# Seven-product feed-forward layers: a new order of ScalarE's and VectorE's work at the turn from products to down projection

### What is the reference?

```python
def swiglu(x, w_gate, w_up, w_down):
    return (jax.nn.silu(x @ w_gate) * (x @ w_up)) @ w_down

x = x + FFN_RES * swiglu(rms_norm(x, P['ffn_norm1'][layer]), P['ffn1_w_gate'][layer],
                         P['ffn1_w_up'][layer], P['ffn1_w_down'][layer])
```

### What was edited?

In a pair: ScalarE makes tile 2's high part directly behind its silu, and silu 3 directly behind the second down piece's high part; the next pair's first high parts come behind them. VectorE leaves out tile 2's low part inside the tile, does tile 3 up to the norm factor directly behind tile 2's product, and makes tile 2's low part then. The next pair's four first sums stand behind the additions q = 4, 7, 10 and 13. Pair 1 is written out, the loop's body is pairs 2 and 3, four rounds, and pair 10 follows. At the beginning of an FFN the first operands' high parts stand earlier in ScalarE's order, the first sums earlier in VectorE's, and the low parts of t3 and n4 are made within pair 1.

```diff
@@ act_pair @@
         act_silu(act, i, it, pair, 2)
+        act_prod(act, i, it, pair, 2)
         split_hi(act, u0 + 1, 2, it)
+        act_silu(act, i, it, pair, 3)
         after(0)
         after(1)
-        act_prod(act, i, it, pair, 2)
-        act_silu(act, i, it, pair, 3)
         after(2)
         after(3)
         act_prod(act, i, it, pair, 3)
@@ act_ffn @@
+        if i == 0:
+            for j in range(3):
+                o(j)
         act_gate_up(act, i, 0)
         if i == 2:
             split_hi(act, u0 + 1, 2)
+        if i:
+            for j in range(3):
+                o(j)
         act_base(act, i)
-        for j in range(3):
-            o(j)
         act_turn(act, i, "t1")
         act_gate_up(act, i, 1)
-        act_turn(act, i, "t2")
         for j in range(3, 6):
             o(j)
+        act_turn(act, i, "t2")
         act_turn(act, i, "t3")
         act_turn(act, i, "n4")
+        act_pair(act, i, None, 1)
         with act.Fori(0, FFN_LOOPS - 1) as it:
             for cc in range(2):
-                act_pair(act, i, it, 1 + cc)
-        act_pair(act, i, None, PAIRS - 2)
+                act_pair(act, i, it, 2 + cc)
         act_pair(act, i, None, PAIRS - 1, False)
@@ dve_product gets low=True; with low=False it leaves out dve_prod_lo; dve_tile @@
-            dve_product(dve, i, it, pair, c, c % 2, (2 * pair + f) % 4, h)
+            dve_product(dve, i, it, pair, c, c % 2, (2 * pair + f) % 4, h, c < 2)
@@ dve_ffn @@
+        def firsts():
+            for m in range(2):
+                for kind in ("s3", "s1"):
+                    sum_first(dve, i, None, 1, m, kind)
         turn_first(dve, i)
         dve_scaled(dve, i, 1, 0)
         dve_whole(dve, i, 1, 0)
+        if i:
+            firsts()
         turn_second(dve, i)
         dve_scaled(dve, i, 1, 1)
+        if i == 0:
+            firsts()
         dve_whole(dve, i, 1, 1)
         for k in range(QUARTER):
             turn_lo(dve, i, "t2", k)
-        for m in range(2):
-            for kind in ("s3", "s1"):
-                sum_first(dve, i, None, 1, m, kind)
-        for name in ("t3", "n4"):
-            for k in range(QUARTER):
-                turn_lo(dve, i, name, k)

         def pair_step(it, pair, follows):
             for m in range(2):
                 sum_second(dve, i, it, pair, m)
+            if pair == 1:
+                for k in range(QUARTER):
+                    turn_lo(dve, i, "t3", k)
             for m in range(2):
                 sum_fourth(dve, i, it, pair, m)
+            if pair == 1:
+                for k in range(QUARTER):
+                    turn_lo(dve, i, "n4", k)
             for c in range(3):
                 dve_tile(dve, i, it, pair, c)
-            if follows:
-                for kind in ("s3", "s1"):
-                    sum_first(dve, i, it, pair + 1, 0, kind)
             dve_tile(dve, i, it, pair, 3)
+            dve_prod_lo(dve, i, it, pair, 2, 0, (2 * pair + 1) % 4, 0)
@@ in the loop over the 16 additions @@
-                if follows and q in (8, 11):
-                    sum_first(dve, i, it, pair + 1, 1, {8: "s3", 11: "s1"}[q])
+                if follows and q in (4, 7, 10, 13):
+                    n = (q - 4) // 3
+                    sum_first(dve, i, it, pair + 1, n // 2, ("s3", "s1")[n % 2])
+        pair_step(None, 1, True)
         with dve.Fori(0, FFN_LOOPS - 1) as it:
             for cc in range(2):
-                pair_step(it, 1 + cc, True)
-        pair_step(None, PAIRS - 2, True)
+                pair_step(it, 2 + cc, True)
         pair_step(None, PAIRS - 1, False)
```

More of the change, by code:

```diff
@@ L894, in pool_ffn @@
             operand_lo(pool, i, None, 1, j)
+        pool_pair(pool, i, None, 1)
         with pool.Fori(0, FFN_LOOPS - 1) as it:
             for cc in range(2):
-                pool_pair(pool, i, it, 1 + cc)
-        pool_pair(pool, i, None, PAIRS - 2)
+                pool_pair(pool, i, it, 2 + cc)
         pool_pair(pool, i, None, PAIRS - 1, False)
@@ L947, in dve_unmixed, with dve_product @@
             nc.vector.tensor_tensor(t, source, rstd[:, half(h)], ALU.mult).then_inc((gate_out, up_out)[m], 1)
-    def dve_product(dve, i, it, pair, c, slot, fs, h):
+    def dve_product(dve, i, it, pair, c, slot, fs, h, low=True):
         n = at(it, 8, PRODS * i + 4 * pair + c + 1)
@@ L953, in dve_product @@
         nc.vector.tensor_tensor(ut[:, slot, :], gt[:, slot, :], ut[:, slot, :], ALU.mult).then_inc(prod_done, 1)
-        dve_prod_lo(dve, i, it, pair, c, slot, fs, h)
+        if low:
+            dve_prod_lo(dve, i, it, pair, c, slot, fs, h)
     def dve_prod_lo(dve, i, it, pair, c, slot, fs, h):
```

### Where does the old version spend its time?

One profiled execution on the slowest core, in us unless ns is written; L12 is line 12 of the kernel. 1 busy time (PEld: TensorE's weight loads), 2 busy tenths in 40 slices (PEclk: granted clock), 3 DMA queues, 4 the chain that ended last, 5 costly groups with the idle time before them and its releaser, 6 DMA issues.

```text
span 2740.4 us, 45039 instructions
## 1 busy us (share of the span) xinstructions
PE 2424.3 (88%) x15488; PEld 2294.0 (84%) x15488; DVE 1678.5 (61%) x3066; ACT 1044.6 (38%) x2225; POOL 1261.9 (46%) x992
## 2 busy tenths in 40 slices
PE   6889898999999979898989798989899988989887
PEld 6889898987667879898989798989886878989886
DVE  7665656755364575656566756565655486666566
ACT  5333333432264333233335333333346343333333
POOL 1545455543122345454545454545455235555543
PEclk9999999999999989999999899999999999999998
DMA  3212122344241212121222121212323102121211
GB/s 119 79 60 77 61 70 68 96 163 147 87 145 62 62 47 82 57 77 61 77 77 81 47 77 61 77 61 73 104 97 105 43 31 93 46 92 46 91 47 54
DMA packets 72763, 212.20 MB, mean 77 GB/s; under 512 B 7696, under 2 KB 22064, under 8 KB 71760
## 3 DMA queue, kind: packets, MB, share of 16 engines
q1 hardware_dynamic: 72656, 210.86, 22.9%
HBM read 192.53 MB, written 18.30 MB: 77 GB/s over the span
## 4 chain that ended last, share of the span: by engine, by line
issue 35%; PE 29%; POOL 20%; DVE 9%; ACT 3%; DMA 2%; SPq 1%; POOLq 0%; DVEq 0%; ACTq 0%
POOL wa L454 15%; PE psb L492 4%; PE psb L493 4%; PE psb L494 4%; POOL wb L415 4%; PE psa L492 3%; PE psa L493 3%; PE psa L494 3%; DMA raw<-in_w 1%; PE psb L1393 1%; PE psa L1529 1%; DVE split L613 1%; PE psa L1362 1%; PE psb L1548 1%; PE psb L1536 1%
## 5 line engine op out<-in xcount | busy, mean ns | idle before, releaser
L454 POOL TENSOR_TENSOR wa<-raw,wa 128x512 fp32r<-128x512 f32 x480 | 660.1, 1393 | 636.1 <-ACT wa L449 634.7
L492 PE MATMUL psb<-acts,wb 128*128 128x320 f32 x1440 | 486.3, 338 | 203.5 <-DVE xs L1010 203.4
L492 PE MATMUL psa<-split,wa 128*128 128x320 f32 (+1 forms) x1440 | 454.9, 316 | 50.3 <-DVE work L926 25.6
L492 PEld LDWEIGHTS psb<-acts,wb 128*128 128x128 f32 x1440 | 300.1, 208 | 217.9 <-DVE xs L1010 217.6
L1010 DVE SCALAR_TENSOR_TENSOR xs<-psb,xs 128x320 f32<-128x320 f32 x720 | 342.9, 485 | 219.9 <-PE psb L494 219.9
L493 PE MATMUL psb<-acts,wb 128*128 128x320 f32 x1440 | 475.2, 330 | 0.0
L494 PE MATMUL psb<-acts,wb 128*128 128x320 f32 x1440 | 473.6, 329 | 0.0
L449 ACT ACTIVATE wa<-raw 128x512 fp32r<-128x512 f32 x480 | 290.8, 622 | 420.9 <-DVE raw L468 334.5
L493 PE MATMUL psa<-split,wa 128*128 128x320 f32 (+1 forms) x1424 | 445.8, 313 | 0.0
L494 PE MATMUL psa<-split,wa 128*128 128x320 f32 (+1 forms) x1424 | 445.5, 313 | 0.0
L415 POOL TENSOR_TENSOR wb<-raw,wb 128x1024 fp32r<-128x1024 f32 (+1 forms) x99 | 234.7, 2371 | 413.7 <-ACT wb L407 386.3
(11 more groups left out here) (269 smaller groups left out, 4879.4 us busy)
## 6 DMA issues: line engine op xcount, KB each, us to landing
raw<-in_w SPq DMA_DIRECT2D x310, 512.0 KB, 4.2
park<-xs SPq DMA_DIRECT2D x2, 2560.0 KB, 8.1
work<-in_c_latT SPq DMA_DIRECT2D x8, 512.0 KB, 3.8
work<-in_c_lat SPq DMA_DIRECT2D x8, 512.0 KB, 3.7
xs<-park SPq DMA_DIRECT2D x1, 2560.0 KB, 12.7
xs<-park SPq DMA_DIRECT2D x2, 1280.0 KB, 5.6
y_out<-xs SPq DMA_DIRECT2D x8, 320.0 KB, 3.4
work<-v_park SPq DMA_DIRECT2D x8, 256.0 KB, 2.9
```

Of the source, the lines that this page charges most:

```text
L454: nc.gpsimd.tensor_tensor(ring_lo[:, r, :], operand(i, pair, KINDS[j // 2], j % 2), ring_hi[:, r, :].bitcast(F32), ALU.subtract).then_inc( ...
L492: nc.tensor.matmul(ps, w[0], xx[1], start=first, stop=False, skip_group_check=more)
```

### How long did it take before?

| | us |
|---|---|
| median of three runs | 2753.3 (2748.0 to 2754.15) |
| the profiled execution, its own time | 2742.31 |
| its span, first to last instruction | 2740.4 |
| TensorE matmul busy in the span | 2424.3 (88%) |
| VectorE busy | 1678.5 (61%) |
| GpSimd busy | 1261.9 (46%) |
| ScalarE busy | 1044.6 (38%) |
| mean granted TensorE clock | 0.944 of full speed |

### What did the forecast say?

TensorE, 88% busy, bounds the kernel and loses 7.7 us a stage behind the products. Gains of 235.8 us (36 stages) and 3.7 (pair 10) take 2742.3 to 2502.8; plus 11.0 makes 2514 us, range 2480 to 2620.

### Faster or slower?

Run time went down by 8.3%.

The changed kernel takes 2524.9 us (median of four runs, 2518.05 to 2533.48) against 2753.7; the ratio is 0.9175 with a 95% interval of 0.9143 to 0.9206. The forecast was 2514 in a range of 2480 to 2620. Its profiled execution took 2527.0 us, with a span of 2525.1: 215.3 less than before, where the sum said 239.5.

A forecast was written before the change was run, and what follows sets the result against it.

The forecast's parts named there:

- the sum: Whole kernel: 235.8 us gained in 36 stages and 3.7 in the last pairs, profiled execution from 2742.3 to 2502.8 us.
- parts 1, 2, 3 and 6: Turn to the down projection: fifth output's stall gone, 1.15 us at the sixth, full clock; a stage takes 39.87 us.
- part 3: VectorE and GpSimd block each other; tile 2's low part starts 0.07 us before GpSimd's, leaving a 1.15 us stall.
- the rival: At the turn GpSimd starts before VectorE's low part: stage 41.1 us, kernel 2562 us; chance 30%.
- the two cases: At the turn, VectorE first costs a 1.15 us stall; GpSimd first costs 2.4 us in all.
- part 6: TensorE's clock in the down projection: a stall of 1.15 us should cost no clock.
- Pair 10: Last pair of each FFN: its stall falls from 2.0 to 1.15 us, 0.9 gained four times, 3.7 us.
- part 4: Four sums among the down projection's additions: costed at nothing, covered by some 2.1 us of TensorE slack behind each addition.
- part 5: SyncE's queue: the next pair's fourth piece is issued 1.55 us later, with three us of cover, so no cost.
- part 8: Unrolling pair 1 adds no work to a stage: nothing.
- part 7: Beginning of an FFN: up to 16 us won or 12 lost over all four FFNs; taken as 0.

The follow-up runs named there:

- the delayed kernel: The changed kernel with one more VectorE instruction of about 0.4 us ahead of tile 2's low part: 2561.7 us, ratio 0.9322.

### Why was the prediction right?

The forecast of 2514 us lies 11 us under the measured 2524.9, and most of the gain came as described. The sum itself was 24 us too hopeful; what it had wrong is named below.

**The stage** (parts 1, 2, 3 and 6 of the change). It came out to 0.01 us: 39.88 against 39.87, on the path forecast, with the stall at the output forecast. Over all 36 stages 233.9 us were gained where the sum said 235.8. How the gain divides was not in the prediction and is what the parts show: from 46.42 us the high part alone leads to 44.3, the sums alone to about 43.9, both without the order of tile 3 to 41.9, all three to 39.88. So they add nearly (2.1, 2.5 and 2.0 us); the order of tile 3 without the other two was not run.

**The exclusion** (part 3). The longer L415 (2.74 us) and the delayed kernel (41.03 against the rival's 41.1) show it in both directions. The prediction said of L934 too that it does not wait, but GpSimd is idle in its row; the run with the high part alone is what shows it (0.88 us beside L415). The choice between the two cases rested on 0.07 us and was 0.02 in truth: the right case, with luck in it. By the equal lengths of the stages it fell the same way in all of them.

**The clock** (part 6). As forecast, it stayed at its higher level behind a wait of 0.90 us, in all 40 down projections, and also behind 1.43 with 0.33. The reason given, pair 10 with its 1.92 us, was thinner than it looked: behind 1.82 us 10 of 36 down projections lost the clock, and behind 1.93 us one pair 10 did. Behind 3.39 us 32 of 36 lost it, behind 3.38 with 0.34 all 36, behind 5.37 all 36. The length of the wait alone therefore does not decide; what else does is open.

**Pair 10** gained 1.0 us each time, 4.1 in all, against 3.7.

**The sums at nothing** (part 4) was right where I used it and thin: with VectorE late by one more wait they cost 1.16 us a stage, at the tenth and thirteenth outputs. The three us of cover for the later DMA (part 5) held, and so did "nothing" for the unrolling (part 8).

**The beginning** (part 7) is the term that failed: 0 us forecast, 14.4 lost, past the bound of 12. I had priced the sums ahead of L926 and only mentioned that t3's and n4's low parts move to where GpSimd works without a pause. By the measured rows t3's low parts cost 1.25 us apiece instead of 0.4 and the fourth sums behind them 1.7 instead of 0.7, and tile 0 with ScalarE's snapshot is queued behind them. The term needed what stands behind these instructions in VectorE's order, and that was left out.

**Not in the sum at all** were the 10.3 us of lower clock in the attention. With the beginning they make the 24 us by which the profiled execution missed the sum: 14.4 + 10.3, and 1.9 from the stages, less some 2 elsewhere. That the forecast of the median was off by only 11 us is luck: the 11 us that I added, because the median before lay that much over its profiled execution, cancelled about half of the miss, and they were not there afterwards; the changed kernel's median lies 2.2 us under its profiled execution.

### What carries over to other kernels?

When an engine that works in order stands between a matmul and its next bank, as VectorE does here, write down the times of its next ten instructions and of those of the engine that it can wait for inside an instruction, here GpSimd. Moving one instruction of 0.49 us past four others was worth 2.0 us a stage. An instruction that waits in this way costs its length plus what remains of the other engine's, so put those with a PSUM input into the overlap and the others before or after it. Two more cheap additions between those that may wait removed the last 1.16 us of wait a stage. Work that is moved into a phase where the other engine hardly pauses must be priced by rows in which the two overlap, with everything that stands behind it in its queue.

### What did the runs show that I had not expected?

Half-clock stretches in a stage that no edit touches differ from kernel to kernel: the same matmuls took between 18.1 and 28.4 us, and 28.4 and 28.3 us in the two profiled executions of the changed kernel. A stage that was not edited is therefore no fixed background, and a gain smaller than about 10 us of this kernel has to be read in the stage's own windows, not in the total.
